# Keys and values of two mLSTM heads projected as one unit of 512 columns

## The edit

The slots of two mLSTM heads go to the neighbouring ring places 2 and 3; one product takes 512 columns from both. A pair of heads spans two phases, and all other slots alternate between places 0 and 1. ScalarE empties one bank for two heads, and the two states share a bank. Head h-2, not h-1, is finished in phase h, so heads 4 and 5 are both finished in the last chain. The order of output slots, their places and the order of the mixed heads in the output projection change with it.

```diff
@@ -90,31 +90,39 @@
 
 BEFORE = [(GATE, 0), (GK, 0), (KV, 0), (KV, 1), (KV, 2), (KV, 3), XQ[0], XQ[1], (GQ, 0)]
 PHASE = [
-    [(GK, 1), GZ[0], MZ[0], (MK, 0), MQ[0], MO[0]],
-    [(GK, 2), GZ[1], (GQ, 1), (MK, 1)],
-    [(GK, 3), MZ[1], (MK, 2), MQ[1], MO[1]],
-    [(GK, 4), (GQ, 2), (MK, 3), XZ[0], MQ[2]],
-    [(GK, 5), GZ[2], MZ[2], (MK, 4), MO[2]],
-    [XZ[1], (MK, 5)],
+    [(GK, 1), GZ[0], (MK, 0), MZ[0], (MK, 1), MQ[0], (MK, 2), (MK, 3)],
+    [(GK, 2), (GQ, 1), (MK, 4), GZ[1], (MK, 5), MO[0], (MK, 6), (MK, 7)],
+    [(GK, 3), MZ[1], (MK, 8), MQ[1], (MK, 9), XZ[0], (MK, 10), (MK, 11)],
+    [(GK, 4), (GQ, 2), (MK, 12), MO[1], (MK, 13), XZ[1], (MK, 14), (MK, 15)],
+    [(GK, 5), GZ[2], (MK, 16), MZ[2], (MK, 17), MQ[2], (MK, 18), (MK, 19)],
+    [MO[2], (MK, 20), (MK, 21), (MK, 22), (MK, 23)],
 ]
-SLOTS = BEFORE + [s for p in PHASE for s in p]
-FIRST_OUT = len(SLOTS)
+SLOTS_AT = [(s, i % RING) for i, s in enumerate(BEFORE)] + [
+    ((GK, 1), 1), ((MK, 0), 2), ((MK, 1), 3), (GZ[0], 0), (MZ[0], 1), (MQ[0], 0),
+    ((GK, 2), 1), ((GQ, 1), 0), (GZ[1], 1), (MO[0], 0),
+    ((GK, 3), 1), (MZ[1], 0), ((MK, 2), 2), ((MK, 3), 3), (MQ[1], 1), (XZ[0], 0),
+    ((GK, 4), 1), ((GQ, 2), 0), (MO[1], 1), (XZ[1], 0),
+    ((GK, 5), 1), (GZ[2], 0), ((MK, 4), 2), ((MK, 5), 3), (MZ[2], 1), (MQ[2], 0), (MO[2], 1),
+]
+FIRST_OUT = len(SLOTS_AT)
 GROUPS = D_MODEL // WCOLS
 OUT_PARTS = [(0, 1), (2, 2), (3, 3)]
 LATE = FIRST_OUT + GROUPS
-ROOM = {FIRST_OUT + 3: 0, FIRST_OUT + 4: 1, FIRST_OUT + 5: 2, FIRST_OUT + 7: 3}
+SLOTS_AT += [((WOUT, i), at) for i, at in enumerate((RING, 0, RING + 1, 1, RING + 2, 2, 3, RING + 3))]
+SLOTS = [s for s, _ in SLOTS_AT]
+ROOMS = 4
+PAIR = slice(2, 4)
 
 
 def place_of(slot):
 
-    return RING + ROOM[slot] if slot in ROOM else (FIRST_OUT - 1 if slot == FIRST_OUT + 6 else slot) % RING
-SLOTS += [(WOUT, GROUPS * r + i) for r in range(2) for i in range(GROUPS)]
-
-MIXED = list(range(GH, GH + 4)) + list(range(GH + MH, GH + MH + XH)) + list(range(GH - 1)) + [GH + 4, GH + 5, GH - 1]
+    return SLOTS_AT[slot][1]
+
+MIXED = [GH, GH + 1, GH + 2, 0] + list(range(GH + MH, GH + MH + XH)) + [1, 2, 3, 4, GH + 3, GH + 4, GH + 5, GH - 1]
 TURNS = [(0, 4), (4, 8), (8, 12), (12, 14), (14, 15), (15, 16)]
-UNITS_OF = {GATE: 2, KV: 2, GK: 4, GQ: 2, MK: NC, OWNP: 1, WOUT: 1}
+UNITS_OF = {GATE: 2, KV: 2, GK: 4, GQ: 2, MK: 1, OWNP: 1, WOUT: 1}
 PRODUCTS_OF = {GATE: 2 * KT, GQ: 2 * KT}
-TICKS = {GATE: 2, KV: 1, GK: 2, GQ: 1, MK: 1, OWNP: 1}
+TICKS = {GATE: 2, KV: 1, GK: 2, GQ: 1, MK: 2, OWNP: 1}
 IN_SLOTS = [s for s in SLOTS if s[0] in (GK, GQ, MK, OWNP)]
...
-def units_of(slots):
-    return [(s, k, n, part) for s, k, n in slots for part in range(UNITS_OF[k])]
+def slot_for(kind, n):
+
+    return SLOTS.index((kind, n // NC * 2 + 1 if kind == MK else n))
+
+
+def units_of(parts):
+
+    return [(slot_for(k, n), k, n // NC, n % NC) if k == MK else (slot_for(k, n), k, n, part)
+            for k, n in parts for part in range(UNITS_OF[k])]
 
 
 FIRST_SIX = [(0, GATE, 0, 0), (0, GATE, 0, 1), (1, GK, 0, 0), (1, GK, 0, 1), (1, GK, 0, 2), (1, GK, 0, 3)]
 FIRST_BANKS = [0, 1, 4, 5, 2, 3]
-UNITS = FIRST_SIX + units_of([(s, k, n) for s, (k, n) in enumerate(SLOTS) if 2 <= s < FIRST_OUT])
+UNITS = FIRST_SIX + units_of(BEFORE[2:] + [u for p in PHASE for u in p])
 ALL_UNITS = len(UNITS)
 
 
+def in_units(slot):
+
+    s = slot + 1 if SLOTS[slot][0] == MK and SLOTS[slot][1] % 2 == 0 else slot
+    return [i for i, u in enumerate(UNITS) if u[0] == s]
+
+
 def last_unit(slot):
 
     if slot < FIRST_OUT:
-        return max(i for i, u in enumerate(UNITS) if u[0] == slot) + 1
+        return max(in_units(slot)) + 1
     return ALL_UNITS + slot - FIRST_OUT + 1
+
+
+def free_after(slot):
+
+    if place_of(slot) >= RING:
+        return unit_of(MK, MH // 2 - 1, 2 * (place_of(slot) - RING) + 1) + 1
+    past = [s for s in range(slot) if place_of(s) == place_of(slot)]
+    return last_unit(past[-1]) if past else 0
...
-    units = {s: [i for i, u in enumerate(UNITS) if u[0] == s] for s in range(len(SLOTS))}
-    ahead = {}
-    for p in range(1, GH):
-        start = phase_units(p)[0]
-        ahead.update({UNITS[start][0] + i: ends[start - 7 + 2 * i] for i in range(AHEAD)})
+    ahead = {slot_for(GK, p + 1): ends[phase_units(p)[0] - 4] for p in range(1, GH - 1)}
     out, last = {}, 0
     for s in range(RING, FIRST_OUT):
-        final = (units[s] or [len(UNITS)])[0] - 1
-        came = ends[units[s - RING][-1]] + LOAD_TICKS if units[s - RING] else 0
+        final = in_units(s)[0] - 1
+        came = ends[free_after(s) - 1] + LOAD_TICKS
...
-                    fed = 7 * n + max(part - 1, 0)
+                    fed = 2 * (7 * n + max(part - 1, 0))
                     if fed:
                         act.wait_ge(S["m_fed"], fed)
-                    act.activation(kend[:, part % 2, :], ps[:, bank, 0:P], ACT.Copy, scale=wend[:, n, part:part + 1])
-                    act.activation(vx[:, part % 2, 0:P], ps[:, bank, P:2 * P], ACT.Copy, scale=rstd_tiles[:, part:part + 1])\
+                    both = ps[:, bank, :].rearrange("p (a n) -> p a n", a=2)
+                    for a in range(2):
+                        act.activation(kend[:, part % 2, a, :], both[:, a, 0:P], ACT.Copy, scale=wend[:, 2 * n + a, part:part + 1])
+                    act.activation(vx[:, part % 2, :, 0:P], both[:, :, P:2 * P], ACT.Copy, scale=rstd_tiles[:, part:part + 1])\
                         .then_inc(S["unit_out"], 1)
                 else:
                     if n:
-                        act.wait_ge(S["m_num"], n)
-                    act.activation(mkown[:, :], ps[:, bank, 0:P], ACT.Copy, scale=rstd_tiles[:, OWN:NC])
-                    act.activation(mvown[:, 0:P], ps[:, bank, P:2 * P], ACT.Copy, scale=txr[:, n:n + 1])\
-                        .then_inc(S["unit_out"], 1)
-                    act.wait_ge(S["m_fed"], 7 * (n + 1))
-                    act.activation(mstate[:, :], ps[:, 7, 0:P + 1], ACT.Copy).then_inc(S["m_state"], 1)
+                        act.wait_ge(S["m_num"], 2 * n)
+                    both = ps[:, bank, :].rearrange("p (a n) -> p a n", a=2)
+                    act.activation(mkown[:, :, :], both[:, :, 0:P], ACT.Copy, scale=rstd_tiles[:, OWN:NC])
+                    for a in range(2):
+                        ins = act.activation(mvown[:, a, 0:P], both[:, a, P:2 * P], ACT.Copy, scale=txr[:, 2 * n + a:2 * n + a + 1])
+                    ins.then_inc(S["unit_out"], 1)
+                    act.wait_ge(S["m_fed"], 14 * (n + 1))
+                    act.activation(mstate[:, :, :], ps[:, 7, 0:2 * (P + 1)].rearrange("p (a n) -> p a n", a=2), ACT.Copy)\
+                        .then_inc(S["m_state"], 1)
...
                     advance(ALL_UNITS)
                     split_hi(LATE)
+                    m_first(MH - 2, ALL_UNITS)
+                    turned_hi(2)
                     z_gate(h)
                     split_hi(LATE + 1)
-                    turned_hi(2)
+                    m_carried(MH - 2)
+                    m_first(MH - 1, ALL_UNITS)
                     split_hi(LATE + 2)
+                    m_square(MH - 2)
+                    m_carried(MH - 1)
                     split_hi(LATE + 3)
-                    m_first(h, ALL_UNITS)
+                    m_square(MH - 1)
                     turned_hi(3)
-                    m_carried(h)
-                    m_square(h)
...
-                pe.matmul(ps[:, 7, 0:P + 1], kend[:, part % 2, :], vx[:, part % 2, :], start=(part == 0),
-                          stop=(part == OWN - 1)).then_inc(S["m_fed"], 1)
+                for a in range(2):
+                    pe.matmul(ps[:, 7, a * (P + 1):(a + 1) * (P + 1)], kend[:, part % 2, a, :], vx[:, part % 2, a, :],
+                              start=(part == 0 and a == 0), stop=(part == OWN - 1 and a == 1), skip_group_check=True)\
+                        .then_inc(S["m_fed"], 1)
 
             st = {"unit": len(FIRST_SIX), "product": 0, "ticks": ends_of(-1)[len(FIRST_SIX) - 1], "out": 0}
 
@@ -1817,15 +1866,19 @@
                         wh, wl = weights(s, part * P, P)
                         mm = pe.matmul(ps[:, bank, 0:2 * QCOLS].rearrange("p (a t) -> p a t", a=2), (wh, wl)[low][:, k, :],
                                        xn[:, :, k, SEQ - QCOLS:], start=(j == 0), stop=(j == products(GQ) - 1))
+                    elif kind == MK:
+                        k, term = divmod(j, TERMS)
+                        mm = pe.matmul(ps[:, bank, :].rearrange("p (a n) -> p a n", a=2),
+                                       (xn_hi, xn_hi, xn_lo)[term][:, k, part * P:(part + 1) * P],
+                                       (w_hi, w_lo, w_hi)[term][:, PAIR, k, :], start=(j == 0), stop=(j == UNIT - 1))
                     else:
-                        t = part if kind == MK else OWN
-                        mm = by_tokens(ps[:, bank, 0:WCOLS], *weights(s), *tokens(t * P, P), j)
```

(147 more changed lines are left out.)

22 lines of the change are left out of this document (6 added, 16 removed).

## The program it belongs to

```python
hn = rms_norm(h_res, norm_g[layer])
proj = hn @ w_in[layer].astype(f32)          # (1024, 1024) @ (1024, IN_COLS)
...
o_gdn = gated_delta_rule(...)                # chunk by chunk, a serial state
o_gdn = rms_norm(from_chunks(o_gdn), gdn_norm_g[layer]).reshape(bsz, seq, GDN_W)
o_gdn = o_gdn * jax.nn.silu(g_z)
...
h_ml = mlstm_chunkwise(to_chunks(mq), to_chunks(mk), to_chunks(mv), ...)
h_ml = from_chunks(h_ml) * jax.nn.sigmoid(m_o).reshape(bsz, seq, MLSTM_HEADS, HEAD_DIM)
h_ml = rms_norm(h_ml, mlstm_norm_g[layer]).reshape(bsz, seq, MLSTM_W)
h_ml = h_ml * jax.nn.silu(m_z)
...
mixed = jnp.concatenate([o_gdn, h_ml, o_mem], axis=-1)
h_res = h_res + mixed @ w_out[layer].astype(f32)
return rms_norm(h_res, final_norm_g).astype(x.dtype)
```

## Baseline

| | us |
|---|---|
| median of 3 runs | 553.79 (552.17 to 554.48) |
| profiled execution, its own time | 549.04 |
| its span, slowest core | 547.3 |
| PE (TensorE products) busy | 516.9 |
| DVE (VectorE) busy | 393.0 |
| ACT (ScalarE) busy | 318.0 |
| 256-column products by tokens and slots, w_hi and w_lo (L1770) | 211.8 + 148.3 |
| 512-column products of GDN keys and values (L1764) | 122.0 + 75.6 |

### One profiled run, no edit

One profiled execution on the slowest core, in us unless ns is written; L12 is line 12 of the kernel. 1 busy time (PEld: TensorE's weight loads), 2 busy tenths in 40 slices (PEclk: granted clock), 3 DMA queues, 4 the chain that ended last, 5 costly groups with the idle time before them and its releaser, 6 DMA issues.

```text
span 547.3 us, 11690 instructions; the slowest of 8 cores (540.0 to 547.3 us)
## 1 busy us (share of the span) xinstructions
PE 516.9 (94%) x4780; PEld 471.5 (86%) x4780; DVE 393.0 (72%) x967; ACT 318.0 (58%) x667; POOL 35.0 (6%) x58
## 2 busy tenths in 40 slices
PE   4999999999999998999999999999998999998895
PEld 2677989889998888998889988899987899997884
DVE  3989896487376895776565869657769757787784
ACT  4978974356395528734186662469442857574722
POOL 3011100000010001100010100001000101000001
PEclk9999989999999999999999999999999999999999
DMA  8962235606004342002220231400423300454701
GB/s 195 349 236 78 78 90 180 213 2 232 1 1 157 90 129 110 1 2 87 86 80 1 77 117 59 156 1 2 154 88 95 148 1 1 138 190 156 230 1 40
DMA packets 25574, 55.46 MB, mean 101 GB/s; under 512 B 13616, under 2 KB 18480, under 8 KB 20528
## 3 DMA queue, kind: packets, MB, share of 16 engines
q1 hardware_dynamic: 25376, 54.44, 30.6%
q10 hardware_dynamic: 144, 0.26, 0.1%
HBM read 53.39 MB, written 1.31 MB: 100 GB/s over the span
## 4 chain that ended last, share of the span: by engine, by line
PE 55%; DVE 17%; ACT 13%; DMA 8%; issue 5%; POOLq 0%; SPq 0%; POOL 0%; DVEq 0%
PE ps L1770 28%; PE ps L1764 10%; DVE w_lo L1140 3%; ACT w_hi L794 2%; ACT gu_hi L784 2%; DVE kc L1248 2%; DMA xn_raw<-in_w_out 2%; PE ps L2208 2%; DMA b_pairs<-cut 2%; PE ps L1785 2%; DMA w_raw<-in_w_in 2%; DMA w_raw<-in_w_mem_kv 1%; PE ps L2221 1%; PE ps L1839 1%; PE ps L1926 1%
## 5 line engine op out<-in xcount | busy, mean ns | idle before, releaser
L1770 PE MATMUL ps<-w_hi,xn 128*128 128x256 f32 x1024 | 211.8, 293 | 3.3 <-DVE w_lo L1140 1.8
L1770 PEld LDWEIGHTS ps<-w_hi,xn 128*128 128x128 f32 x1024 | 164.9, 190 | 5.5 <-DVE w_lo L1140 2.2
L1770 PE MATMUL ps<-w_lo,xn 128*128 128x256 f32 x512 | 148.3, 290 | 0.0
L1764 PE MATMUL ps<-xn,w_hi 128*128 128x512 f32 x384 | 122.0, 398 | 1.0 <-DVE w_lo L1140 1.0
L1140 DVE TENSOR_TENSOR w_lo<-w_raw,w_hi 128x512 fp32r<-128x512 f32 x156 | 101.6, 681 | 7.1 <-ACT w_hi L794 5.1
L1770 PEld LDWEIGHTS ps<-w_lo,xn 128*128 128x128 f32 x512 | 97.4, 190 | 0.4
L1764 PEld LDWEIGHTS ps<-xn,w_hi 128*128 128x128 f32 x384 | 71.5, 190 | 17.1 <-DVE w_lo L1140 1.9
L1764 PE MATMUL ps<-xn,w_lo 128*128 128x512 f32 x192 | 75.6, 394 | 0.0
L794 ACT ACTIVATE w_hi<-w_raw 128x2048 fp32r<-128x2048 f32 x38 | 72.1, 1915 | 4.3 <-DMA w_raw<-in_w_mem_kv 3.7
L1764 PEld LDWEIGHTS ps<-xn,w_lo 128*128 128x128 f32 x192 | 36.3, 189 | 7.5
L1700 DVE TENSOR_SCALAR zed<-ps,sm 128x128 f32<-128x128 f32 x48 | 16.8, 349 | 31.1 <-PE ps L2208 30.7
(11 more groups left out here) (356 smaller groups left out, 1019.1 us busy)
## 6 DMA issues: line engine op xcount, KB each, us to landing
w_raw<-in_w_in SPq DMA_DIRECT2D x30, 1024.0 KB, 6.0
w_raw<-in_w_mem_kv SPq DMA_DIRECT2D x4, 1024.0 KB, 10.7
w_raw<-in_w_out SPq DMA_DIRECT2D x4, 1024.0 KB, 6.6
xn_raw<-in_w_out SPq DMA_DIRECT2D x4, 1024.0 KB, 9.3
x_in<-in_xt SPq DMA_DIRECT2D x7, 512.0 KB, 11.7
w_raw<-in_w_in SPq DMA_DIRECT2D x2, 512.0 KB, 10.5
mem_raw<-in_mem_t SPq DMA_DIRECT2D x1, 1024.0 KB, 10.9
mem_tok<-in_mem SPq DMA_DIRECT2D x2, 512.0 KB, 18.0
```

The costliest lines, as they stand in the source:

```text
L1764: return pe.matmul(dst, (wh, wh, wl)[term][:, k, :], (xh, xl, xh)[term][:, k, :], start=(j == 0), stop=(j == UNIT - 1))
L1770: return pe.matmul(dst, (xh, xh, xl)[term][:, k, :], (wh, wl, wh)[term][:, k, :], start=(j == 0), stop=(j == UNIT - 1))
```

## Measured

Run time went up by 8.2%.

The changed kernel takes 598.7 us (median) where the kernel before takes 553.6 us in the same session: 1.082 times as long, 95% interval 1.079 to 1.086. The profiled execution has a span of 597.8 us, 50.5 us more.

A forecast was written before the change was run, and what follows sets the result against it. TensorE, busy 516.9 of 547.3 us, was taken to bound the changed stages. Of 8.5 us saved there 6 were counted, plus 1 us at the end: 553.8 - 7 = 547 us, range 540.5 to 557.

The forecast's parts named there:

- the reloads into two places would be late by little: Ring places 0 and 1: load plus split 10.6 us against 72 ticks of filling, 8.5 us; little waiting expected.
- the strongest way to the other side: Slower case: reloads late in all phases by 2 us each, last chain 3 us longer; 558 us; slower given 0.22.
- the ticks lie between inverse levels, stretched by other work: Filling before a reloaded slot's first product: its 72 ticks mostly lie between inverse levels, stretched by other work; little waiting.
- the wide products save 7 us: mLSTM key and value products on TensorE: 1,152 of 256 columns become 576 of 512; 138 us become 131 us.
- fewer breaks between the units 1.5 us: State products between units on TensorE: 21 breaks of four passes replace 42 of two, some 1.5 us less.
- of which 6 us arrive: Of 8.5 us saved on TensorE, 6 us reach the end, as VectorE's answer in chain steps is hardly hidden.
- 1 us gained at the end: Last chain: last mLSTM head goes before the last split, but a second head is added; 1 us gained.
- 558 us at the worst: Whole kernel, slower case: reloads 2 us late in every phase and last chain 3 us longer; slower given 0.22.

## Afterwards

### Why the prediction was wrong

The main cause: in each of five phases the cut of one weight slot into high and low part is placed behind the last unit ahead of that slot, so TensorE waits 5.4 to 7.7 us for it (37.2 us of waits for the low part in all, 1.8 before) and then works for a while at half clock, which in the fourth phase cost 2.2 us more (24 products in 5.09 us, 2.87 at full clock). With those five cuts one unit earlier and nothing else changed, the time fell from 1.082 to 1.033 times that of the kernel before, some 27 us of the 45.

- **Forecast: the reloads into two places would be late by little, and even the strongest way to the other side had 2 us a phase.** This is the step that failed. It counted load plus split, 10.6 us, against 72 ticks of filling (about 8.5 us of products), and took for granted that the split starts when the data is there. It does not: the order is fixed by a plan with an allowance of 45 ticks for a load. In each of the five phases one place comes round in 72 or 80 ticks with no unit boundary after 45 ticks except the last, while in the kernel before, by its plan, a place came round after 240 ticks or more in these phases, but for the very first slot (80 ticks, with a boundary after 48). In the fourth phase's trace the cut began 13.9 us after the data had landed. The number 45 stood in the code of the kernel before, and the diff kept it.
- **Forecast: the ticks lie between inverse levels, stretched by other work, so there is slack.** The other work is also on ScalarE: 4.9 us of decay tables lie just ahead of the late cut. Extra time for the load hardly mattered: with one more unit ahead of the slot the kernel took 565.6 us, with the earlier cut alone 567.3.
- **The forecast had no term for TensorE's clock.** After the long waits the granted clock is 0.50, and the mean of the cores fell from about 0.99 to between 0.94 and 0.95. TensorE's busy time grew by 18.8 us, though the wide products should have made it shorter.
- **Forecast: the wide products save 7 us and fewer breaks between the units 1.5 us, of which 6 us arrive.** The mechanism of the width is right and its size too large: with each wide product made as two narrow ones again, and the cuts one unit earlier in both kernels, the time rose by 4.4 us. The 1.5 us for the breaks do not come out of the traces: a break of two passes took 0.22 to 0.23 us before and one of four passes takes 0.44 us now, so 21 breaks of four passes cost about what 42 of two passes did (9.2 against 9.2 to 9.7 us). In the changed kernel the gain of the width is lost under the waits.
- **Forecast: 1 us gained at the end, by taking the last mLSTM head off the late load, though a second head is added.** From the last copy of the mLSTM state to the end the traced execution had 42.0 us before and has 43.1 after: 1 us lost. The sign is wrong and the size small.
- **Forecast: 558 us at the worst.** By its own terms (6 us gained, 2 us lost in each of five phases, 3 us in the last chain) the sum is 553.8 - 6 + 10 + 3 = 561 us. That too is far from 598.7.
- **What stays open.** With the cuts moved in four ways the best ratio is 1.025 (1.017 to 1.032), though the width gives back 0.8%. The rest, about 3% of the time, showed as a wait at another place each time: the load itself, eight low pieces in a row for a pair, a low piece that blocks the copy of the inverse. In the best of these kernels (one more unit ahead of the slot, the slot ahead of a pair cut early, the allowance at 24 ticks) the third and fifth phase are within 1 us of the kernel before, and most of what is left lies in the second and fourth; why there was not tried. That places which come round sooner are the common cause of these waits is argued from the traces; no run had the pairs with more ring places.

### What to carry to other kernels

When a ring gets shallower, go through every constant of the schedule that was chosen for the deep one: an allowance in ticks that was harmless at 240 ticks of distance can pick the last position of all at 72. Ask of each buffer not only whether it can be ready in time, but at which instruction of which in-order engine the work on it is placed, and what stands ahead of it there. And price a wait of TensorE by its length plus the time in which the work behind it runs at the lower clock: here a wait of 7.1 us cost 9.3.

### What the runs showed of the hardware

- The lower clock level also came after a short wait. In the kernel with one more unit ahead of the slot, TensorE had been busy 9.9 of 10 us and then 4.1 of 6 us, with small products of the inverse among them and one wait of 1.87 us; the granted clock was then 0.54 for 11 us in which TensorE was busy throughout. By an estimate the low clock costs some 5 us there (11 us at 0.54 do the work of 5.9 at full clock), more than the wait itself. The wait alone does not decide it: with the slot ahead of the pair cut earlier, TensorE still waited 1.6 us at that place and the granted clock stayed at 1.00.
- A value between the two levels appears: in the last phase of the changed kernel the windows 526 to 534 us have TensorE busy all the time at a granted clock of 0.81.

```profile
526.00:530.00 4.00, 4.00 (x18) 3.38 (x17) 3.79 (x7) 3.55 (x7) 0.00 (x0) 0.81 0.88 338
530.00:534.00 4.00, 4.00 (x22) 3.52 (x21) 0.84 (x2) 1.91 (x6) 0.00 (x0) 0.81 0.20 31
```

  The same value stands in the windows of core 2, of the same die, and in none of the other six cores there. What brings it on was not tried.
- Twenty-four 512-column products that read their columns from two ring places stream in 5.50 us in the kernel with the earlier cuts, as good as the 5.46 us from one place before:

```profile
502.92 5.50 PE ps L1871 x24
```

  The Trainium skill, page "TensorE: Matmul & The Clock Gate", section "Wait — 56ns, not 53.3ns?", gives the distance between products at full clock as the columns divided by 2.4 GHz plus 2.5 ns; by it 512 columns take 215.8 ns and two times 256 take 218.3 ns, an estimate of 1.4 us over 576 products. The traces have 229 ns against 2 x 120 ns, an estimate of 6.3 us over 576 products, and the kernel with narrow products alone in their place took 4.4 us more, so here the measurement decides: a product of 256 columns takes 13 ns above its columns at 2.4 GHz (256 / 2.4 = 107 ns), not 2.5.
